# Retention heads: normalisation as a step of its own, key scalings on ScalarE, a wider gap between scores and outputs, own banks for outputs

## What was changed

The key scalings of `kT` all go to ScalarE. `c1` is split: outputs and statistics stay in `c1`, the two ScalarE activations that normalise become a step `c1b`, 1.3 slots later. `c1` takes its bank from banks 4 and 5 alone; scores, transposes and state updates share 6 and 7. The output projection, which took turns on seven banks, gets banks 0 to 3. The gap from `c0` to `c1` goes from 1.2 to 1.6 slots for the latent cores (which also begin 0.5 slots earlier) and from 1.2 to 2.6 for the prompt cores, whose second one begins 3.9 slots after the first instead of 3.0.

```diff
--- before.py
+++ after.py
@@ -891,10 +891,11 @@
         R["b_Sm"] = [S.dma_buf("Sm0"), S.dma_buf("Sm1")]
         R["b_rcs"] = S.dma_buf("rcs"); R["b_rowi"] = S.dma_buf("rowi"); R["b_ns"] = [S.dma_buf(f"nsd{i}") for i in range(3)]
         R["b_DF"] = Buf("DF"); R["b_DB"] = Buf("DB")
-        R["pair"] = Ring([0, 2]); R["core"] = Ring([4, 5, 6, 7])
+        R["pair"] = Ring([0, 2]); R["core"] = Ring([6, 7]); R["obank"] = Ring([4, 5])
         R["sc"] = Ring([0, 1]); R["on"] = Ring([(sqr[:, 2, :], b_sq[2]), (sqr[:, 3, :], b_sq[3])] + [(AR.bf(512), Buf(f"on{i}")) for i in range(2)])
 
     def ret_alloc():
+        bank_ring.items = list(range(4))
         cs = wsl[:, R["slot"], :].bitcast(F32)
         R["cos"] = cs[:, 0:1024]; R["sin"] = cs[:, 1024:2048]
         S.dma("sp", R["rowi"], d_rconst[:, 768:1024], writes=[R["b_rowi"]])
@@ -1029,10 +1030,7 @@
                             dst = R["kfb"][:, o0, :]
                             sv_ = pv[:, cl[0], par, :]
                         sc_ = dk[:, d, par, h:h + 1]
-                        if par == 0:
-                            act(dst, sv_, AF.Identity, [b_ps[bk], b_ret], bb, scale=sc_)
-                        else:
-                            ts(dst, sv_, sc_, None, ALU.mult, None, [b_ps[bk], b_ret], bb)
+                        act(dst, sv_, AF.Identity, [b_ps[bk], b_ret], bb, scale=sc_)
             return f
 
         def upd_mm(d, slot, vsrc, vb):
@@ -1087,7 +1085,7 @@
 
             def c1():
                 u = st["u"]
-                bk = R["core"].next()
+                bk = R["obank"].next()
                 su = small_ring.next()
                 sm = smallt[:, su, :]
                 for ih in range(2):
@@ -1111,6 +1109,11 @@
                 tt(sm[:, 16:18], sm[:, 16:18], mhalf[:], ALU.pow, [b_small[su], b_id], [b_small[su]], eng="pool")
                 ts(sm[:, 18:20], mean, -1.0, None, ALU.mult, None, [b_small[su]], [b_small[su]], eng="pool")
                 tt(sm[:, 20:22], sm[:, 18:20], sm[:, 16:18], ALU.mult, [b_small[su]], [b_small[su]], eng="pool")
+                st["su"] = su; st["bk"] = bk
+
+            def c1b():
+                su = st["su"]; bk = st["bk"]
+                sm = smallt[:, su, :]
                 on, onb = R["on"].next(); st["on"] = (on, onb)
                 for ih in range(2):
                     act(on[:, ih * 256:(ih + 1) * 256], ps[:, bk, ih * 256:(ih + 1) * 256], AF.Identity, [b_ps[bk], b_small[su]], [onb],
@@ -1126,7 +1129,7 @@
                            identb[:], [onb, b_id], [b_ps[bk]], inc=(dvc == 1 and ih == 1))
                 gv = R["G"][:, 2 * h:2 * h + 2, gt:gt + 256]
                 tt(gv, pb[:, 0:512].rearrange("p (k n) -> p k n", k=2), gv, ALU.mult, [b_ps[bk], R["b_G"][h][t]], [R["b_G"][h][t]])
-            return [c0, c1, c2]
+            return [c0, c1, c1b, c2]
 
         items = []
 
@@ -1147,13 +1150,13 @@
             at(22.8 + 0.4 * i, updP(s_, d))
         at(19.9, lambda: release(blkA)); at(23.9, lambda: release(blkB))
         for i in range(4):
-            c0, c1, c2 = core(i, i // 2, True)
-            b_ = 16.2 + 1.9 * i
-            at(b_, c0); at(b_ + 1.2, c1); at(b_ + 3.8, c2)
+            c0, c1, c1b, c2 = core(i, i // 2, True)
+            b_ = 15.7 + 1.9 * i
+            at(b_, c0); at(b_ + 1.6, c1); at(b_ + 2.9, c1b); at(b_ + 4.4, c2)
         for i in range(2):
-            c0, c1, c2 = core(i, 2, False)
-            b_ = 26.2 + 3.0 * i
-            at(b_, c0); at(b_ + 1.2, c1); at(b_ + 3.8, c2)
+            c0, c1, c1b, c2 = core(i, 2, False)
+            b_ = 26.2 + 3.9 * i
+            at(b_, c0); at(b_ + 2.6, c1); at(b_ + 3.9, c1b); at(b_ + 5.4, c2)
         return items
 
     def ret_out_steps(hook):
```

## The program it belongs to

```python
proj = h @ w_qkvg                      # q, k, v, g: 4 heads of 256 each
if use_rope: q, k = axial_rope(q), axial_rope(k)      # latent tokens only
q = q * RET_DK ** -0.5
# per head, forward and backward, chunk by chunk:
scores = (qc @ kc.T) * decay_mask
intra  = scores @ vc
inter  = (qc @ s) * q_decay
s_new  = s * chunk_decay + (kc * k_decay).T @ vc
# then, over both directions:
o = o_f + flip(o_b)
o = (o - mean(o)) * rsqrt(var(o) + EPS)               # over the 256 of a head
out = (silu(g) * o * gn_w) @ w_o
```

## The kernel as it stood

| | |
|---|---|
| time, median of 3 runs | 1488.22 us (1486.34 to 1489.22) |
| the profiled execution's own time, and its span on the slowest core | 1485.17 us, 1483.3 us |
| span of the 8 cores | 1476.7 to 1483.3 us |
| mean granted TensorE clock of the 8 cores | 0.941 to 0.956 |
| PE busy | 1296.7 us, 87% |
| VectorE, ScalarE, GpSimd busy | 851.2 us (57%), 532.7 us (36%), 177.8 us (12%) |
| the chain that ended last | PE 77%, VectorE 8%, issue 5%, DMA 5%, ScalarE 3%, GpSimd 2% |

### Profiler output for the unedited kernel

How to read it: one execution, slowest core, us unless ns; L and a number is a source line. 1 busy time by engine, 2 the same in 40 slices (tenths; PEclk the granted TensorE clock), 3 DMA queues, 4 the chain that set the end, 5 groups by cost and what they waited for, 6 DMA issues and landing times.

```text
span 1483.3 us, 21272 instructions; the slowest of 8 cores (1476.7 to 1483.3 us)
## 1 busy us (share of the span) xinstructions
PE 1296.7 (87%) x6986; PEld 630.2 (42%) x6986; DVE 851.2 (57%) x1246; ACT 532.7 (36%) x862; POOL 177.8 (12%) x262
## 2 busy tenths in 40 slices
PE   1677999998999999999787888888779999999993
PEld 0233544433444444444345455555324444444441
DVE  3276354546566656568854535354574666555586
ACT  1467788844511122211633333333254111111102
POOL 3275000000000000000021221313100000000000
PEclk9888999999999999999989989989999999999996
DMA  9805333303342355566003031223223522332004
GB/s 176 225 0 83 74 58 58 57 15 57 58 85 47 68 104 96 89 111 108 19 35 86 15 71 30 44 57 64 51 50 56 94 34 53 57 58 51 8 1 170
DMA packets 18570, 99.13 MB, mean 67 GB/s; under 512 B 2080, under 2 KB 3616, under 8 KB 8864
## 3 DMA queue, kind: packets, MB, share of 16 engines
q0 software_dynamic: 11168, 75.01, 28.5%
q1 hardware_dynamic: 7296, 22.77, 4.5%
HBM read 161.24 MB, written 11.53 MB: 116 GB/s over the span
## 4 chain that ended last, share of the span: by engine, by line
PE 77%; DVE 8%; issue 5%; DMA 5%; ACT 3%; POOL 2%; DVEq 0%; ACTq 0%; POOLq 0%; SPq 0%
PE ps L296 76%; DVE xT L320 2%; DMA xT<-xin 1%; DMA wsl<-wqkv 1%; ACT arena L307 1%; DVE tmr L311 1%; DMA wsl<-w_mod 1%; DVE sqr L311 1%; DVE arena L311 1%; ACT hT L307 1%; ACT rsr L307 1%; DVE rsr L311 1%; DVE smallt L1107 1%; POOL smallt L311 1%; PE ps L299 1%
## 5 line engine op out<-in xcount | busy, mean ns | idle before, releaser
L296 PE MATMUL ps<-hT,wsl 128*128 128x512 bf16 x2544 | 593.5, 389 | 30.2 <-DVE rsr L311 9.5
L307 ACT ACTIVATE arena<-ps 128x512 bf16<-128x512 f32 (+3 forms) x436 | 270.9, 625 | 498.0 <-PE ps L296 481.7
L296 PE MATMUL ps<-arena,wsl 128*128 128x512 bf16 x1728 | 388.0, 380 | 7.3 <-ACT arena L307 2.8
L296 PEld LDWEIGHTS ps<-hT,wsl 128*128 128x128 bf16 x2544 | 252.3, 100 | 333.8 <-issue 66.0
L320 DVE SCALAR_TENSOR_TENSOR xT<-ps,modT,xT 128x512 f32<-128x512 f32 x432 | 317.1, 749 | 85.1 <-PE ps L296 61.4
L311 DVE TENSOR_TENSOR arena<-arena 128x512 bf16<-128x512 f32 x192 | 132.8, 692 | 204.2 <-ACT arena L307 202.4
L296 PEld LDWEIGHTS ps<-arena,wsl 128*128 128x128 bf16 x1728 | 160.5, 98 | 198.3 <-issue 11.1
L296 PE MATMUL ps<-arena 128*128 128x512 bf16 (+1 forms) x800 | 188.9, 339 | 15.4 <-ACT arena L307 8.9
L296 PE MATMUL ps<-scT,wsl 128*128 128x2 bf16 x768 | 109.4, 165 | 20.7 <-DMA wsl<-w_mod 18.1
L296 PEld LDWEIGHTS ps<-arena 128*128 128x128 bf16 x800 | 80.1, 101 | 71.6 <-issue 24.4
L764 DVE RECIPROCAL rsr<-ps 128x512 f32<-128x512 f32 x16 | 53.7, 3358 | 59.6 <-PE ps L296 59.6
(11 more groups left out here) (91 smaller groups left out, 745.7 us busy)
## 6 DMA issues: line engine op xcount, KB each, us to landing
wsl<-w POOLq DMA_DIRECT2D x32, 1024.0 KB, 9.0
wsl<-w_mod POOLq DMA_DIRECT2D x24, 1024.0 KB, 9.9
wsl<-wr POOLq DMA_DIRECT2D x8, 1024.0 KB, 9.7
xT<-xin SPq DMA_DIRECT2D x3, 2048.0 KB, 19.2
yT<-xT SPq DMA_DIRECT2D x12, 512.0 KB, 2.7
ns<-tmr SPq DMA_DIRECT2D x16, 256.0 KB, 5.0
wsl<-wqkv POOLq DMA_DIRECT2D x3, 1024.0 KB, 25.8
wsl<-wo POOLq DMA_DIRECT2D x2, 1024.0 KB, 9.0
```

Source lines behind the costliest of these rows:

```text
L296: return S.op("pe", lambda: nc.tensor.matmul(out, lhsT, rhs, start=start, stop=stop), r, w, inc)
L307: return S.op("act", lambda: nc.scalar.activation(out=out, in_=in_, func=func, **kw), r, w)
```

## A guess before measuring

TensorE sets the retention stage's pace but idles, mostly waiting for masked scores. Net 13.5 + 5 - 3.5 - 1 = 14 us a head, three times in full plus about a quarter, gives 45 us: 1444 us, range 1426 to 1470.

## Measured

Change in run time: -3.6%.

The changed kernel took 1433.86 us (median of 4 runs) against 1487.28 us for the kernel before, a ratio of 0.9638 with a 95% interval of 0.9608 to 0.9669: 53.4 us less. The span of the slowest core in the profile went from 1483.3 to 1430.0 us.

The account below looks back on a forecast made before the run.

Parts of the forecast that it names:

- its own link: Retention stage: VectorE loses the scalings, ScalarE reaches the normalisation when statistics are ready, prompt scores get more lead; all on the path.
- the longest wait, 5.8 us at the second prompt chunk: TensorE's wait: the same queue plus a key rotation ahead of the mask, with one projection piece between scores and outputs.
- 1.4 slots more lead for the prompt scores: Prompt cores: another 1.4 slots of lead for the scores, on the path; no size of its own.
- 13.5 us of idle time: TensorE idle in the 80 us taken for one head, mostly waiting for masked scores; counted as 13.5 us removed.
- 5 us of lower clock: TensorE's lowered clock in one head: worth at most 8.6 us more, part within idle time, so 5 us counted.
- 3.5 us of waits for the two shared banks: New waits a head: about 1 us after prompt keys' scaling, 2 us after state updates, 3.5 us with small ones.
- 1 us of clock left: TensorE in each head: 1 us of clock subtracted from the gain.
- 14 us net: Gain a head, 13.5 + 5 - 3.5 - 1; three times in full and about a quarter for the last head.
- added ScalarE time off the path: ScalarE: the change adds time there, claimed to lie off the path; no size given.
- the last head and its surroundings: Last head, whose tail mixes with the output projection: about a quarter of the 14 us gain.
- The forecast's rival: Two banks cost 1 us at each of 25 uses a head: 100 us against some 80 removed, 1508 us; slower 0.06.

## Review

### Why the prediction was right

The forecast was 1444 us, 45 us faster, in a range of 1426 to 1470; measured were 1433.86 us and 53.4 us. The direction, the mechanism and the place were right, the size a little low.

**The main cause: one chain through three in-order engines, cut in two places.** In the kernel before, the statistics of an output chunk go from TensorE to VectorE and GpSimd, and ScalarE had the normalisation next in its order and stood until they came. Behind it were the key scalings, which alternated with VectorE, and behind VectorE's share stood the mask product that TensorE needed for the next outputs. The timeline of the kernel before, by engine (start, duration, engine, line, what, idle before with its releaser):

```profile
943.30 1.22 ACT L307 ACTIVATE sqr<-ps,smallt 128x256 bf16<-128x256 f32 x2 [3.06 <-PE ps L296]
944.42 0.68 ACT L307 ACTIVATE arena<-ps,dk 128x512 bf16<-128x512 bf16 x1
...
943.01 0.19 POOL L311 TENSOR_TENSOR smallt<-smallt 128x2 f32<-128x2 f32 x1
...
945.21 0.48 DVE L316 TENSOR_SCALAR arena<-ps,dk 128x512 bf16<-128x512 bf16 x1 [3.96 <-ACT arena L307]
946.65 0.48 DVE L316 TENSOR_SCALAR arena<-ps,dk 128x512 bf16<-128x512 bf16 x1 [0.96 <-ACT arena L307]
...
947.38 0.68 DVE L311 TENSOR_TENSOR sqr<-ps,maskt 128x512 bf16<-128x512 f32 x1
```

ScalarE is idle 3.06 us and starts 0.1 us after GpSimd's last statistic ends at 943.20 (the profile names a matmul as releaser, but the normalisation needs GpSimd's result). VectorE stands 3.96 us for ScalarE, and the mask product ends at 948.06; TensorE, which had stood 4.18 us, starts at 948.32. That ScalarE and VectorE take their instructions strictly in order is also what the Trainium skill says, in "PSUM — Partial Sum Buffer", section "Engine vs sequencer instructions"; these rows agree: the scaling starts at 944.42, behind the normalisation.

The runs show that either cut is enough for two thirds of the gain. With the key scalings moved to ScalarE and nothing else changed, the kernel took 0.9760 of the time before, 36 us less; with only the normalisation issued later, 0.9748, 37 us less. Together they do not bring 73 us, because they cut the same chain: the changed kernel with only the old gap put back has both cuts, and the split banks, and took 0.9681, 47 us less.

**The links are not additive: the forecast did not say so.** It named each part as acting on its own link, and gave a sum for all of them. The sum held, but a reader could have taken the parts as shares of it. Taken out of the finished change one at a time they cost 33 us (the later normalisation), 13.5 us (the scalings on ScalarE) and 6 us (the gap, at the edge of the uncertainty: the two intervals just overlap). The first is dear there for another reason than in the old kernel: scores, transposes and updates then share two banks, and a transpose waited 5.42 us for a bank that ScalarE had not read out.

**The gap is worth little.** The forecast put the longest wait, 5.8 us at the second prompt chunk, down to the same queue plus a rotation of the keys ahead of the mask product, and counted 1.4 slots more lead for the prompt scores among the links on the path, without a figure of its own. This is the wait before the change:

```profile
907.03 1.01 PE L296 MATMUL ps<-arena,sqr 128*128 128x256 bf16 x4 [5.77 <-DVE sqr L311]
```

and this is the same wait with the scalings alone moved:

```profile
958.93 0.60 PE L296 MATMUL ps<-arena,sqr 128*128 128x256 bf16 x4 [2.59 <-DVE sqr L311]
```

So some 3.2 us were the queue and 2.6 us the rotation. Only this second share is the gap's, and with the old gap put back into the finished change 2.4 us of it return, 6 us in the whole kernel.

**The terms of the sum.** For one head the forecast was 13.5 us of idle time and 5 us of lower clock removed, 3.5 us of waits for the two shared banks and 1 us of clock left, 14 us net. A head went from 78.5 to 62.5 us, 16.0 us. The waits left are 4.2 us, close to the 3.5, and stand where they were expected: 1.1 us at transposes behind the prompt keys' scaling and 1.7 us at transposes behind a state copy. One head of the kernel before, and one of the changed kernel, each from the first scaling of the prompt keys to the next head's (length, then busy time of PE, PEld, DVE, ACT and POOL, the clock, the DMA share, GB/s):

```profile
944.42:1022.87 78.45, 64.89 (x408) 40.57 (x408) 36.34 (x66) 27.30 (x42) 19.20 (x35) 0.89 0.29 61
848.54:911.01 62.47, 58.14 (x410) 37.62 (x409) 34.15 (x61) 31.24 (x47) 18.59 (x34) 1.00 0.31 60
```

TensorE's idle time fell from 13.6 to 4.3 us, 9.2 us where 13.5 - 3.5 = 10 were forecast. Its busy time fell by 6.8 us (64.9 to 58.1) with the clock going from 0.89 to 1.00, where 5 - 1 = 4 were forecast: the term that was too small is the clock, and nothing of it was left to pay. The span of the slowest core fell by 53.3 us, three heads of it 48, so the last head and its surroundings brought 5 us instead of some 3.5. The forecast called the added ScalarE time off the path; the chain of the changed kernel does pass through the four scalings of the prompt keys, at the price of the 1.1 us that the forecast counted as a bank wait.

**The way to the other side did not open.** The forecast's rival, 1 us of waiting at each of the 25 uses of the two shared banks in a head, would have given 1508 us (it set some 80 us removed against it; four times the forecast's own 13.5 + 5 is 74, so 1514). There are four such waits in a head, of 0.7 to 1.7 us. In the kernel with four banks in turn for all steps, the waits for the state copy are not among the longest, so the split of the banks seems to cost something; its price is open, because in that run the last latent chunk of a head normalised a state update instead of its outputs. What own banks do is to allow a normalisation so late (1.3 slots); that they save time by themselves was seen in no run, and a kernel with both cuts on four shared banks, in the correct order, was not run.

### What to carry to other kernels

When the busiest engine waits for an engine that is mostly idle, follow that engine's queue backwards: here the wait began at an instruction that was issued too early, on another engine, and that stood at the head of an in-order queue. Issue such an instruction when its input will be there, or keep work with two engines in turn out of the queue that others depend on; either cut the chain here and brought 36 or 37 us, and both together (with the split banks) some 10 us more than one. A step issued later holds its buffer longer, so look at who takes that buffer in between.

### What the runs showed of the hardware

The statistics path is long for its size. In the changed kernel four GpSimd operations on 128x2 elements take from 782.33 to 784.15 us, 1.8 us, of which the power alone is 0.72 us; with the two VectorE statistics before them, the normalisation starts 3.6 us after the first statistic. These are its rows:

```profile
780.61 0.43 DVE L1105 BATCH_NORM_STATS2 smallt<-ps 128x6 f32<-128x256 f32 x1 [4.07 <-PE ps L296]
...
782.33 0.23 POOL L316 TENSOR_SCALAR smallt<-smallt 128x2 f32<-128x2 f32 x1 [2.95 <-DVE smallt L1106]
782.70 0.72 POOL L311 TENSOR_TENSOR smallt<-smallt,mhalf 128x2 f32<-128x2 f32 x1
...
783.96 0.19 POOL L311 TENSOR_TENSOR smallt<-smallt 128x2 f32<-128x2 f32 x1
...
784.25 1.22 ACT L307 ACTIVATE sqr<-ps,smallt 128x256 bf16<-128x256 f32 x2 [3.94 <-POOL smallt L311]
```

The clock went with the waits. Before, windows with waits of 4.2 and 5.8 us show granted clocks of 0.83, a mix of 2.4 and 1.2 GHz; in the change a head with four waits of 0.7 to 1.7 us stays at 1.00, although PE is idle 5.8 us in 80. So in this kernel taking the long waits away gave back more than the waits themselves (6.8 us a head of busy time beside 9.2 us of idle time), and the few short ones left cost only their own time. The length of the longest wait does not tell the clock by itself: with only the normalisation issued later, the 20 us window from 880 us shows 0.83 and its longest wait is 3.1 us, and the kernel before has a window, from 800 us, with 4.2 us idle, a wait of 2.8 us and a clock of 1.00.
